# Token-major K by DMA transposes instead of identity matmuls, in a four-layer hybrid mLSTM backbone

## The edit

The identity matmuls, their eight PSUM banks a layer and their evictions are gone. SyncE's queue issues eight DMA transposes a layer instead, each from one head and half of `kf_fm` (128 features by 512 tokens, bf16, 128 KB) to four token tiles of `k_tm`, after the eviction of that part. The transposes stand in that queue behind the first state loads of the layer and ahead of the later ones. The scan waits for all eight.

```diff
@@ -286,10 +286,10 @@
             return Sig(nc, ctx, name, per, head, step)
 
 
-        D_EV = [("kf", 0), ("kf", 2), ("q", 0), ("q", 2), ("v", 0), ("v", 2), ("kf", 4), ("kf", 6), ("q", 4), ("q", 6), ("kt", 0),
-                ("kt", 2), ("v", 4), ("v", 6), ("kt", 4), ("kt", 6)] + [(st, i) for st in ("xp", "su", "yc") for i in range(0, 8, 2)]
-        A_EV = [("kf", 1), ("kf", 3), ("q", 1), ("q", 3), ("v", 1), ("v", 3), ("kf", 5), ("kf", 7), ("q", 5), ("q", 7), ("kt", 1),
-                ("kt", 3), ("v", 5), ("v", 7), ("kt", 5), ("kt", 7)]
+        D_EV = [("kf", 0), ("kf", 2), ("q", 0), ("q", 2), ("v", 0), ("v", 2), ("kf", 4), ("kf", 6), ("q", 4), ("q", 6),
+                ("v", 4), ("v", 6)] + [(st, i) for st in ("xp", "su", "yc") for i in range(0, 8, 2)]
+        A_EV = [("kf", 1), ("kf", 3), ("q", 1), ("q", 3), ("v", 1), ("v", 3), ("kf", 5), ("kf", 7), ("q", 5), ("q", 7),
+                ("v", 5), ("v", 7)]
         A_EV += [("xp", i) for i in (1, 3, 5, 7)]
         A_EV += [("su", 1), ("su", 3), ("d", 0), ("d", 1), ("su", 5), ("d", 2), ("d", 3), ("d", 4), ("d", 5), ("su", 7), ("d", 6), ("d", 7)]
         A_EV += [("ya", i) for i in range(8)] + [("yc", i) for i in (1, 3, 5, 7)]
@@ -302,6 +302,7 @@
         wg_ld, wpool_ld, wsgu_ld = (sig(n, per=1, step=16) for n in ("wg_ld", "wpool_ld", "wsgu_ld"))
         bg_ld, bsgu_ld, gml_ld = (sig(n, per=1, step=16) for n in ("bg_ld", "bsgu_ld", "gml_ld"))
         cin_ld = [sig(f"cin_ld{i}", per=3, step=16) for i in range(2)]
+        kt_ld = sig("kt_ld", per=8, step=16)
         cin1_ld = [sig(f"cin1_ld{i}", per=1, step=16) for i in range(2)]
         c_st = [sig(f"c_st{i}", per=4, step=16) for i in range(2)]
         m_st = sig("m_st", per=1, step=16)
@@ -310,7 +311,7 @@
         p_x = sig("p_x")
         p_ada, p_ada0 = sig("p_ada"), sig("p_ada0")
         p_sq = sig("p_sq", per=4)
-        p_xp, p_su, p_sv, p_q, p_kf, p_kt, p_v = (sig(n, per=8) for n in ("p_xp", "p_su", "p_sv", "p_q", "p_kf", "p_kt", "p_v"))
+        p_xp, p_su, p_sv, p_q, p_kf, p_v = (sig(n, per=8) for n in ("p_xp", "p_su", "p_sv", "p_q", "p_kf", "p_v"))
         p_g, p_cum, p_tr = (sig(n, per=1) for n in ("p_g", "p_cum", "p_tr"))
         p_bc = sig("p_bc", per=1)
         p_sgu, p_d, p_ya, p_s, p_o, p_yct = (sig(n, per=8) for n in ("p_sgu", "p_d", "p_ya", "p_s", "p_o", "p_yct"))
@@ -490,14 +491,10 @@
             assign(("g", l))
             for i in range(4, 8):
                 assign_unit(l, "q", i)
-            for i in range(4):
-                assign_unit(l, "kt", i)
             assign(("cum", l))
             for i in range(4, 8):
                 assign_unit(l, "v", i)
             assign(("tr", l))
-            for i in range(4, 8):
-                assign_unit(l, "kt", i)
             for t in range(NT):
                 assign_unit(l, "s", t)
                 assign_unit(l, "sv", t)
@@ -666,15 +663,6 @@
             def ada(l, ng):
                 ada_mm(("ada", l, ng), tile(("ada", l, ng), d_mod.pre(ADA_N[l, ng]))[:, 0:4], p_ada)
 
-            def k_by_tokens(l, tiles):
-                for t in tiles:
-                    ps = tile(("kt", l, t), ev(l, "kt", t))
-                    for n in range(4):
-                        q.wait_ge(ev(l, "kf", t // 4 * 4 + n))
-                    for hd in range(4):
-                        m = mm(ps[:, hd * 128:(hd + 1) * 128], kf_fm[:, hd, tok(t)], ident_bf[:])
-                    m.then_inc(p_kt.sem, 1)
-
             def scores(l, t):
                 ps = tile(("s", l, t), d_p0.at(l, t * 2 + 1))
                 for n in range(4):
@@ -813,7 +801,6 @@
                         m = mm(ps[:, t * 16:(t + 1) * 16], u_fm[:, kc, tok(t)], wg[:, kc, :], kc == 0, kc == KC - 1)
                 m.then_inc(p_g.sem, 1)
                 proj_fm(l, "q", ("q", l), p_q, range(4, 8))
-                k_by_tokens(l, range(4))
                 ps = tile(("cum", l), d_gp.at(l, 3))
                 q.wait_ge(d_gp.at(l, 2))
                 for dr in range(2):
@@ -823,7 +810,6 @@
                 ps = tile(("tr", l), d_q2.at(l, 1))
                 q.wait_ge(d_gp.at(l, 4))
                 mm(ps[:, 0:128], G_tm[:].rearrange("p t g -> p (t g)"), ident[:]).then_inc(p_tr.sem, 1)
-                k_by_tokens(l, range(4, 8))
                 for t in range(NT):
                     scores(l, t)
                     proj_tm(l, "sv", ("sv", l), p_sv, a_vn, (t,))
@@ -832,8 +818,7 @@
                         q.wait_ge(d_dg.at(l))
                         mm(ps[:, 0:256], ones_f[:], Dg[:].rearrange("p a b -> p (a b)")).then_inc(p_bc.sem, 1)
                 proj_tm(l, "xp", ("xp", l), p_xp, None, range(8))
-                q.wait_ge(ev(l, "kt", 6))
-                q.wait_ge(ev(l, "kt", 7))
+                q.wait_ge(kt_ld.at(l, 7))
                 q.wait_ge(d_p0.at(l, 15))
                 ndv = psum[0][:].rearrange("p (h c) -> p h c", h=4)
                 upv = psum[1][:].rearrange("p (h c) -> p h c", h=4)
@@ -1093,9 +1078,7 @@
                 q.wait_ge(a_gt.at(l, 0))
                 act(gt0[:], gt0[:], AF.Ln, bias=1.0).then_inc(a_gt.sem, 1)
                 copies(l, "q", p_q, fm(q_fm), (5, 7))
-                copies(l, "kt", p_kt, tm(k_tm), (1, 3))
                 copies(l, "v", p_v, tm(v_tm), (5, 7))
-                copies(l, "kt", p_kt, tm(k_tm), (5, 7))
                 for t in range(0, NT, 2):
                     for k in range(2):
                         q.wait_ge(p_sv.at(l, t + k))
@@ -1331,7 +1314,6 @@
                 q.wait_ge(a_gt.at(l, 1))
                 stt(G_tm[:, :, 8:16], fg, 0.0, gt0[:], ALU.min, ALU.subtract).then_inc(d_gp.sem, 1)
                 copies(l, "q", p_q, fm(q_fm), (6,))
-                copies(l, "kt", p_kt, tm(k_tm), (0, 2))
                 q.wait_ge(p_cum.at(l))
                 copy(b_tm[:].rearrange("p t (d g) -> p t d g", d=2),
                      bank("cum", l)[:, 0:64].rearrange("p (d t g) -> p t d g", d=2, t=NT)).then_inc(d_gp.sem, 1)
@@ -1345,7 +1327,6 @@
                 q.wait_ge(d_q2.at(l, 1))
                 tt(Dg[:], ident[:, :].unsqueeze(2).to_broadcast([128, 128, 2]),
                    Q2[:].unsqueeze(1).to_broadcast([128, 128, 2]), ALU.mult).then_inc(d_dg.sem, 1)
-                copies(l, "kt", p_kt, tm(k_tm), (4, 6))
 
                 def masked(t):
 
@@ -1684,6 +1665,10 @@
                     if l:
                         q.wait_ge(d_cs.at(l - 1, 4 + dr))
                     state_in(0, dr, cin[dr][:], cin_ld[dr])
+                for h in range(2):
+                    for hd in range(4):
+                        q.wait_ge(ev(l, "kf", h * 4 + hd))
+                        s_.dma_start_transpose(out=k_tm[:, h * 4:h * 4 + 4, hd * 128:hd * 128 + 128], in_=kf_fm[:, hd, half(h)]).then_inc(kt_ld.sem, 16)
                 q.wait_ge(a_ssq.at(l, 7))
                 for dr in range(2):
                     state_in(1, dr, cin1[dr], cin1_ld[dr])
```

## The computation

```python
for l in range(DEPTH):                                # DEPTH = 4, D_MODEL = 1024, D_FF = 4096
    u = rmsnorm(x, g_norm1) * (1 + sc1) + sh1
    xp, su, sv, q, k, v, o_pre, gate_pre, br_pre = jnp.split(u @ w_in, points, axis=-1)   # q, k, v: 512 wide
    y_a = pool_branch(xp, w_pool, pool_scale, grid)
    y_b = sgu_branch(su, sv, g_sgu, w_sgu, b_sgu)
    y_c, C_out, n_out, m_out = mlstm_branch(q, k, v, o_pre, gate_pre, b_gates, g_mlstm, C0, n0, m0)
    x = x + gt1 * (merged @ w_out)                    # merged: gated sum of the three branches
    x = x + gt2 * (jnp.square(jax.nn.relu(u2 @ w_ff1)) @ w_ff2)

# mlstm_branch, one chunk of the scan; k is used twice, over features and over tokens:
s = jnp.einsum('bthd,bshd->btsh', qc, kc) * w_intra                       # contracts over features d
C_new = decay[..., None, None] * C + jnp.einsum('bsh,bshd,bshe->bhde', w_state, kc, vc)   # over tokens s
```

## The kernel as it stood

| what | value |
|---|---|
| time, median of 3 runs | 2179.95 us (2179.18 to 2181.14) |
| span of the profiled execution, slowest core | 2178.8 us (cores 2173.4 to 2178.8) |
| mean granted TensorE clock, both dies | 0.991 and 0.990 |
| PE busy | 2085.4 us, 96% |
| PEld (weight loads of TensorE) busy | 1031.5 us, 47% |
| DVE busy | 1027.7 us, 47% |
| ACT busy | 754.4 us, 35% |
| GpSimd's DMA queue | 59,904 packets, 213.02 MB, 57.5% of 16 engines |
| hardware DMA queue (SyncE's) | 15,872 packets, 27.85 MB, 4.2% of 16 engines |
| the chain that ended last | PE 80%, DVE 8%, issue 6%, DMA 3%, ACT 2% |

### One profiled run, no edit

One profiled execution on the slowest core, in us unless ns is written; L12 is line 12 of the kernel. 1 busy time (PEld: TensorE's weight loads), 2 busy tenths in 40 slices (PEclk: granted clock), 3 DMA queues, 4 the chain that ended last, 5 costly groups with the idle time before them and its releaser, 6 DMA issues.

```text
span 2178.8 us, 35572 instructions; the slowest of 8 cores (2173.4 to 2178.8 us)
## 1 busy us (share of the span) xinstructions
PE 2085.4 (96%) x12154; PEld 1031.5 (47%) x12380; DVE 1027.7 (47%) x2125; ACT 754.4 (35%) x1511; POOL 220.7 (10%) x420
## 2 busy tenths in 40 slices
PE   3999999999999999999999999999999999999998
PEld 2554444444454444444445544444444544444445
DVE  2387666221248785521136867532023877652112
ACT  3344425320235432531043442443023454263102
POOL 1001110111101000111100100011110100000100
PEclk7999999999999999999999999999999999999999
DMA  9649795888535654599834844578983484345512
GB/s 179 125 110 159 113 174 87 142 148 149 100 68 130 124 91 84 85 155 155 137 56 98 171 84 87 87 115 144 149 131 49 121 151 70 68 78 87 93 34 78
DMA packets 75951, 243.17 MB, mean 112 GB/s; under 512 B 10240, under 2 KB 11776, under 8 KB 75776
## 3 DMA queue, kind: packets, MB, share of 16 engines
q0 software_dynamic: 59904, 213.02, 57.5%
q1 hardware_dynamic: 15872, 27.85, 4.2%
HBM read 422.31 MB, written 12.65 MB: 200 GB/s over the span
## 4 chain that ended last, share of the span: by engine, by line
PE 80%; DVE 8%; issue 6%; DMA 3%; ACT 2%; DVEq 0%; POOL 0%; SPq 0%; ACTq 0%; POOLq 0%
PE psum L618 80%; DVE s_C L1205 2%; DMA s_arena<-x 1%; DMA s_wslot<-w_ada 1%; DVE s_ftiles L1205 1%; DVE s_p0t L1205 1%; DMA s_wslot<-w_in 1%; DVE s_arena L1212 1%; DVE s_C L1208 1%; DVE s_vw_ext L1205 0%; ACT s_arena L954 0%; ACT s_u_fm L954 0%; DVE s_arena L1208 0%; DVEq L93 0%; ACT L954 0%
## 5 line engine op out<-in xcount | busy, mean ns | idle before, releaser
L618 PE MATMUL psum<-s_u_fm,s_wslot 128*128 128x512 bf16 x4237 | 976.9, 380 | 26.8 <-DMA s_wslot<-w_in 11.5
L618 PEld LDWEIGHTS psum<-s_u_fm,s_wslot 128*128 128x128 bf16 x4352 | 418.7, 98 | 505.2 <-issue 34.2
L618 PE MATMUL psum<-s_arena,s_wslot 128*128 128x512 bf16 x1994 | 474.4, 379 | 3.2
L618 PEld LDWEIGHTS psum<-s_arena,s_wslot 128*128 128x128 bf16 x2048 | 199.4, 98 | 238.0 <-issue 1.9
L1208 DVE SCALAR_TENSOR_TENSOR s_x_fm<-psum,s_modfm,s_x_fm 128x512 f32<-128x512 f32 x128 | 95.7, 750 | 399.5 <-PE psum L618 399.5
L954 ACT ACTIVATE s_ftiles<-psum 128x512 f32<-128x512 f32 x224 | 133.7, 597 | 376.0 <-PE psum L618 375.9
L954 ACT ACTIVATE s_tmpb<-psum 128x512 bf16<-128x512 f32 x256 | 151.7, 596 | 269.2 <-PE psum L618 268.2
L618 PE MATMUL psum<-s_wslot,s_u_fm 128*128 128x512 bf16 x992 | 229.0, 379 | 1.7
L954 ACT ACTIVATE s_ftiles<-s_x_fm 128x512 bf16<-128x512 f32 x108 | 63.5, 622 | 302.1 <-DVE s_x_fm L1208 302.1
L954 ACT ACTIVATE s_arena<-psum 128x512 bf16<-128x512 f32 x144 | 83.7, 593 | 198.3 <-PE psum L618 198.1
L618 PEld LDWEIGHTS psum<-s_wslot,s_u_fm 128*128 128x128 bf16 x1024 | 98.2, 98 | 108.3
(11 more groups left out here) (142 smaller groups left out, 1730.4 us busy)
## 6 DMA issues: line engine op xcount, KB each, us to landing
s_wslot<-w_in POOLq DMA_DIRECT2D x104, 512.0 KB, 9.2
s_wslot<-w_ff POOLq DMA_DIRECT2D x104, 512.0 KB, 7.7
s_wslot<-w_ada POOLq DMA_DIRECT2D x96, 512.0 KB, 11.4
s_wslot<-poolm POOLq DMA_DIRECT2D x36, 512.0 KB, 5.4
s_wslot<-w_branch POOLq DMA_DIRECT2D x24, 512.0 KB, 9.4
s_arena<-w_ff POOLq DMA_DIRECT2D x24, 512.0 KB, 15.6
c_out<-s_Cout SPq DMA_DIRECT2D x32, 258.0 KB, 8.5
s_wslot<-w_out POOLq DMA_DIRECT2D x16, 512.0 KB, 6.8
```

The costliest lines, as they stand in the source:

```text
L618: return t_.matmul(out, lhsT=lhsT, rhs=rhs, start=start, stop=stop)
```

## Expected

The prediction took TensorE to bound this stage and subtracted only its saved matmuls: 2179.95 - 7.1 = 2172.8, so it predicted 2173.0 us, range 2168.0 to 2193.0.

## Measured

About level: a run takes 0.42% less time than it did.

The changed kernel took 2170.78 us, the kernel before 2180.97 us, medians of five runs each; the ratio is 0.9958, with a 95% interval of 0.9945 to 0.9971, so it is faster by 6.3 to 12.0 us. (One run of each was in a slower state, 2530.34 us for the changed kernel, with the cores of one die at a granted clock of 0.82 to 0.83, and 2220.76 us for the kernel before; the ratio leaves both out.) The profiled execution had a span of 2169.2 us on its slowest core, with mean granted clocks of 0.990 to 0.992 on all cores, as before.

What follows compares the result with a forecast made beforehand.

Steps and rivals of the forecast that it cites:

- the saved matmuls: TensorE's queue before the state scan: two blocks of 16 identity matmuls removed, 0.89 us each, 1.78 us a layer, 7.1 us in all.
- the relief of VectorE and ScalarE: Before the scan: four evictions fewer on each engine, two of VectorE's 1.28 us together; nothing more counted for it.
- The transposes are in time and do not hold up the weight loads: SyncE's queue: the last four transposes have 47 us before the scan; weight loads delayed by less than their lead.
- The cost of one packet: DMA engines: 92 ns a packet, so 0.5 MB in 2,048 packets takes 12 us over 16 engines, which fits.
- The way to a slower kernel: Serial transposes, 10 us or more each: 80 us from 605, scan waits some 12 us a layer, near 2221 us; slower 0.28.

## Review

### Why the prediction was right

**TensorE's queue is what the saved matmuls shorten: right, and shown.** The prediction was 1.78 us a layer from two blocks of 16 identity matmuls at 0.89 us, 7.1 us in all. From the gate matmuls of a layer to the first matmul of its state scan, the median core's time fell from 47.71 to 45.86 us in the first, third and fourth layers and from 48.71 to 46.86 in the second: 1.85 us each, 7.4 us in all. That TensorE no longer issues these matmuls is the main cause of the faster kernel. With the identity matmuls put back into the changed kernel and nothing else (no copies of their results, transposes kept), the kernel took 2178.58 us, ratio 0.9998 to the kernel before (0.9988 to 1.0008), and that stretch of the second layer went back from 46.86 to 48.70 us.

**No more was counted for the relief of VectorE and ScalarE: right in the sum, but a row was misread on the way.** The prediction said that VectorE, busy 26.71 of the 29 us before the scan, is relieved just where it is fullest. It is not: the two copies stood at 643.99 to 645.27 us, and the full stretch runs from 645 to 674 us. In the 29 us that answer to it in the changed kernel VectorE was busy for 26.73 us. Nor does the scan wait for the relieved work. In the second layer its first PSUM bank waits for ScalarE's copy of the last pooling tile, and ScalarE had waited for TensorE until just before it; TensorE's wait was 0.84 us before, 0.84 after and 0.84 in every variant. In the other three layers TensorE reached the scan without a wait, before and after. The run with the copies still left out but the matmuls back gained nothing that can be seen.

**The transposes are in time and do not hold up the weight loads: right.** They are issued from 601.8 to 624.9 us in the second layer and first used at 669.6. Taken out of the changed kernel (the state update reads Q in place of token-major K), they left the time at 2171.57 us against 2170.78 with them, and the stretch from the gate matmuls to the scan at 46.86 us. Added to the kernel before, they left it at 2179.61 against 2179.69 us. The Trainium skill, page "DMA: Bandwidth & Descriptors", section "Rules for kernel authors", wants DMA transposes from different queues serialized and says that a transpose next to ordinary DMAs needs nothing. That rule is on what has to be kept apart, not on time; that the transposes here, all in one queue beside weight loads, also cost no time is what the two runs show.

**The cost of one packet was sized wrong, by a factor of 3.5.** The estimate took 92 ns a packet from the other traffic of the hardware queue and came to 12 us over the 16 DMA engines for half a layer's transposes. The number of packets was nearly right: 17,408 more for 32 transposes, 16,384 of which are 4.19 MB at 256 bytes. But the queue's share of the 16 engines rose only from 4.2% to 5.5%, and 1.3% of 16 x 2169.2 us is 451 us, some 26 ns a packet. The earlier packets of that queue carried 27.85 MB in 15,872, 1.75 KB each, so their mean was no price for small ones. The error was harmless because 12 us and the 3.3 us that 26 ns a packet give both fit into the 45 us there were.

**The way to a slower kernel, 10 us or more for one transpose and one after another, did not come.** With all eight of a layer issued in a row from some 14 us ahead of the scan, the kernel took 2172.19 us (one run). One takes 1.18 us of the queue and lands a median 4.6 us after its issue, and the next does not wait for that landing.

**The size: 2173.0 us predicted, 2170.78 measured.** The medians differ by 10.2 us, of which the four layers explain 7.4. The profiles show 1.7 us more in the start-up, ahead of the first layer's gate matmuls, which start at 93.31 us before and at 91.63 after (median cores). Nothing ties that to the change: the kernel before with the transposes added, and nothing taken away, reached the same point at 91.46 us and still took 2179.61, and the changed kernel with the matmuls back reached it at 91.03 and took 2178.58. A further 22 runs put the kernel before at 2179.69 us, 8.9 us above the changed kernel. In them the span of the median core was 2174.2 us, 2.0 us less than in the profiled execution (2176.2), and 8.0 us more than the 2166.2 of the changed kernel; with the matmuls back it was 2174.0. What is left between 7.4 and these 8.0 to 8.9 us stays open. The saved 7.4 us lie within the measured 6.3 to 12.0 us.

### What to carry to other kernels

In a kernel whose TensorE queue is full, a layout change by identity matmuls costs its issue time in full (0.89 us for 16 of 128 columns), and DMA transposes from SBUF to SBUF can be free when their source is ready early enough. Here they were, with the last issued 45 us before its use; with all eight issued in a row from 14 us before it, two of the four layers started the scan some 0.6 us late. Take the gain from TensorE's queue alone: relief of another engine counts only if the last wait before the next stage ends on work that was relieved, and here three layers had no such wait, and in the remaining one it ended on a copy that itself waited for TensorE. Compare the length of stretches between two landmarks: in the sums of busy time matmul records can be missing (226 in the profile of the kernel before), and the first layer's gate matmuls started up to 4 us apart on the cores of one execution.

### What the runs showed of the hardware

A DMA transpose of a bf16 tile of 128 x 512 (128 KB) from SBUF to SBUF takes a median 1.18 us of the issuing queue (12.8 us at most, in the changed kernel) and lands 2.4 us after its issue at the earliest. The median to landing was 4.6 us with the transposes where the change puts them and 4.0 when all eight followed each other late; the longest was 20.1 us. Where nothing else used the DMA engines, a series was paced by its issue, 128 KB in 1.18 us or 111 GB/s; eight in a row beside other traffic took 10.77 us of the queue, 97 GB/s. The DMA view of the changed kernel from 601 to 607 us, in 40 slices of 0.15 us, shows the bursts and the idle gaps between them:

```profile
DMA  0000000000000499950000899820004999510008
GB/s 0 0 0 0 0 0 0 0 0 0 0 0 0 97 229 227 201 110 11 0 0 20 184 229 218 179 43 0 0 0 92 229 220 208 111 14 0 0 17 176
DMA packets 1745, 0.42 MB, mean 70 GB/s; under 512 B 1745, under 2 KB 1745, under 8 KB 1745
```

Each whole burst reaches 229 GB/s with the engines 90% busy or more. The Trainium skill, page "DMA: Bandwidth & Descriptors", section "Latency and other measured facts", gives an effective 261 GB/s for a transpose with a non-contiguous middle dimension, which is what the destination `k_tm` is (128 of 512 columns in each of four token tiles). The bursts come near it, but the series as a whole, at 111 GB/s, does not.
